# The residual of the last stage: from VectorE additions to TensorE identity products

## The edit

All nine tiles get their residual by identity products. Tile 2 joins tiles 0 and 1 ahead of the last expert's products; tiles 3 to 8 get the identity products, both experts' products and their waits in one run. The square of ScalarE and the normalisation of VectorE read PSUM for every tile, and a pair of banks is free once its tile is normalised (`s_fo`), no longer once VectorE has added (`s_x1`).

```diff
--- before.py
+++ after.py
@@ -111,7 +111,6 @@
 GR_BANKS = 2
 JOIN = NE - 2
 JOIN_BANK = (0, 6, 2, 4)
-BY_PE = (0, 1)
 PB = 4
 
 
@@ -1500,12 +1499,8 @@
             slot(NE)
 
             for t in range(NT + 1):
-                if t in BY_PE:
-                    act.wait_ge(s_down, downs(NE - 1) + t + 1)
-                    x = ps[:, JOIN_BANK[t]:JOIN_BANK[t] + 2, :]
-                else:
-                    act.wait_ge(s_x1, 2 * (NT + 1) + t + 1 - len(BY_PE))
-                    x = x1[0:rows(t), t].rearrange("p (c n) -> p c n", c=2)
+                act.wait_ge(s_down, downs(NE - 1) + t + 1)
+                x = ps[0:rows(t), JOIN_BANK[t % 4]:JOIN_BANK[t % 4] + 2, :]
                 if t:
                     act.wait_ge(s_fs, t)
                 act.activation(gt[0:rows(t)], x, ACT.Square, accum_out=ss[0:rows(t), 16 + t:17 + t]).then_inc(s_fs, 1)
@@ -2296,25 +2291,15 @@
             when_overflow(dve, overflow)
             slot(NE)
 
-            def joined(t):
-                r = rows(t)
-                dve.wait_ge(y_in[t][0], y_in[t][1] + 16)
-                dve.wait_ge(s_down, downs(NE - 1) + t + 1)
-                b = JOIN_BANK[t % 4]
-                x = x1[0:r, t].rearrange("p (c n) -> p c n", c=2)
-                dve.tensor_tensor(x, ps[0:r, b:b + 2, :], x, ALU.add).then_inc(s_x1, 1)
-
             def final(t):
                 r = rows(t)
                 rooted("f", t)
                 out, gain = [v.rearrange("p (c n) -> p c n", c=2) for v in (x1[0:r, t], gbc[0:r])]
-                x = ps[:, JOIN_BANK[t]:JOIN_BANK[t] + 2, :] if t in BY_PE else out
+                x = ps[0:r, JOIN_BANK[t % 4]:JOIN_BANK[t % 4] + 2, :]
                 dve.scalar_tensor_tensor(out, x, rst[0:r, 16 + t:17 + t], gain, ALU.mult, ALU.mult).then_inc(s_fo, 1)
 
             dve.wait_ge(s_g1, 48)
             for t in range(NT + 3):
-                if t <= NT and t not in BY_PE:
-                    joined(t)
                 if 1 <= t <= NT + 1:
                     dve.wait_ge(s_fs, t)
                     mean("f", t - 1, D)
@@ -2894,25 +2879,24 @@
                 r, b = rows(t), JOIN_BANK[t % 4]
                 for half in range(2):
                     cs = slice(512 * half, 512 * half + 512)
-                    if i == 0 and t in BY_PE:
-                        pe.matmul(ps[:, b + half, :], ident[:], x1[:, t, cs], start=True, stop=False)
+                    if i == 0:
+                        pe.matmul(ps[0:r, b + half, :], ident[0:r, 0:r], x1[0:r, t, cs], start=True, stop=False)
                     for lo in range(2):
                         ins = pe.matmul(ps[0:r, b + half, :], oneh_t[i][:, t, 0:r], ysp[i][:, lo, cs],
-                                        start=i + lo == 0 and t not in BY_PE, stop=i + lo == 2)
+                                        start=False, stop=i + lo == 2)
                 return ins
 
             pe.wait_ge(s_rs1, 4)
-            for t in BY_PE:
+            for t in range(3):
                 pe.wait_ge(y_in[t][0], y_in[t][1] + 16)
                 join(t, 0)
             pe.wait_ge(s_ya, y_reads(NE - 1))
             pe.wait_ge(s_yv, y_reads(NE - 1))
             for t in range(NT + 1):
-                if t - 4 in BY_PE:
-                    pe.wait_ge(s_fo, t - 3)
-                elif t >= 4:
-                    pe.wait_ge(s_x1, 2 * (NT + 1) + t - 3 - len(BY_PE))
-                if t not in BY_PE:
+                if t >= 3:
+                    pe.wait_ge(y_in[t][0], y_in[t][1] + 16)
+                    if t >= 4:
+                        pe.wait_ge(s_fo, t - 3)
                     join(t, 0)
                 join(t, 1).then_inc(s_down, 1)
```

## What the kernel has to compute

```python
x = x + mix @ w_out
x = x + hier_moe(rmsnorm(x, norm2), ...)
y_prompt = rmsnorm(xp, norm_f_g)      # 1024 x 1024
y_sample = rmsnorm(xs, norm_f_g)      #    8 x 1024

def rmsnorm(x, g):
    y = x * rsqrt(mean(x * x, axis=-1) + EPS)
    return y * g
```

## The kernel as it stood

| | |
|---|---|
| time, median of three runs (lowest to highest) | 917.7 us (916.82 to 920.81) |
| profiled execution, its own time | 914.89 us |
| span of that execution | 913.1 us |
| TensorE (PE) busy in the span | 788.1 us, 86% |
| VectorE (DVE) busy | 561.8 us, 62% |
| ScalarE (ACT) busy | 444.9 us, 49% |
| GpSimd (POOL) busy | 249.2 us, 27% |
| from 895 to 900 us: TensorE, VectorE busy, granted TensorE clock | 4.52 us, 5.00 us, 1.00 |
| from 900 to 905 us: the same | 3.15 us, 5.00 us, 1.00 |

### Profiler output for the unedited kernel

How to read it: one execution, slowest core, us unless ns; L and a number is a source line. 1 busy time by engine, 2 the same in 40 slices (tenths; PEclk the granted TensorE clock), 3 DMA queues, 4 the chain that set the end, 5 groups by cost and what they waited for, 6 DMA issues and landing times. The chain is left out here.

```text
span 913.1 us, 16430 instructions
## 1 busy us (share of the span) xinstructions
PE 788.1 (86%) x6255; PEld 494.6 (54%) x6255; DVE 561.8 (62%) x921; ACT 444.9 (49%) x855; POOL 249.2 (27%) x170
## 2 busy tenths in 40 slices
PE   3999979959899989976999998882389999998785
PEld 2766634335546644423566665441277787676551
DVE  6643569775444632248688875245675677787748
ACT  5432012557662412236467675234435757777733
POOL 2112987721134000002001000000424453532204
PEclk8999989979999999997999999986579999999998
DMA  9415795501031368881011101153596989999864
GB/s 310 102 50 151 234 300 183 194 0 47 1 99 47 93 224 256 258 279 69 25 70 70 71 24 47 47 209 129 190 312 222 293 259 302 304 338 342 233 207 186
DMA packets 98691, 154.70 MB, mean 169 GB/s; under 512 B 13573, under 2 KB 63301, under 8 KB 98610
## 3 DMA queue, kind: packets, MB, share of 16 engines
q1 hardware_dynamic: 91266, 132.97, 43.8%
q0 software_dynamic: 5728, 16.94, 7.3%
q10 hardware_dynamic: 1616, 3.70, 1.1%
HBM read 128.97 MB, written 27.48 MB: 171 GB/s over the span
## 5 line engine op out<-in xcount | busy, mean ns | idle before, releaser
L912 POOL TENSOR_TENSOR kv<-kv,gt 128x1024 f32<-128x1024 f32 x32 | 80.6, 2540 | 50.3 <-DMA kv<-in_cache_k 50.2
L2329 PE MATMUL ps<-hT_reg,w_reg 128*128 128x344 f16 x288 | 90.1, 313 | 3.5 <-DVE hT_reg L1564 3.5
L2330 PE MATMUL ps<-hT_reg,w_reg 128*128 128x344 f16 x288 | 89.9, 312 | 0.0
L2331 PE MATMUL ps<-hT_reg,w_reg 128*128 128x344 f16 x288 | 89.9, 312 | 0.0
L940 POOL TENSOR_TENSOR rst<-rst,neghalf 128x1 f32<-128x1 f32 (+3 forms) x27 | 24.8, 918 | 225.9 <-DVE rst L1861 225.9
L980 POOL DMA_INDIRECT sum_scratch<-kv,dest x23 | 59.4, 2583 | 89.9 <-DMA sum_scratch<-kv,dest 78.3
L2329 PE MATMUL ps<-w_reg,hT_reg 128*128 128x512 f16 x192 | 73.1, 381 | 1.9 <-ACT kv L1161 1.9
L2330 PE MATMUL ps<-w_reg,hT_reg 128*128 128x512 f16 x192 | 73.0, 380 | 0.0
L2331 PE MATMUL ps<-w_reg,hT_reg 128*128 128x512 f16 x192 | 72.9, 380 | 0.0
L1880 DVE TENSOR_REDUCE mxs<-ps 128x1 f32<-128x640 f32 (+7 forms) x48 | 45.7, 952 | 29.9 <-PE ps L2688 29.8
L2329 PE MATMUL ps<-hT_reg,dg_reg 128*128 128x128 f16 (+5 forms) x256 | 54.1, 238 | 2.0 <-DVE hT_reg L2157 2.0
(11 more groups left out here) (429 smaller groups left out, 2085.6 us busy)
## 6 DMA issues: line engine op xcount, KB each, us to landing
kv<-in_cache_k SPq DMA_DIRECT2D x64, 256.0 KB, 3.4
w_reg<-in_w_gate SPq DMA_DIRECT2D x16, 1024.0 KB
w_reg<-in_w_up SPq DMA_DIRECT2D x16, 1024.0 KB
w_reg<-in_w_down SPq DMA_DIRECT2D x16, 1024.0 KB, 14.8
w_reg<-in_w_in SPq DMA_DIRECT2D x12, 1024.0 KB, 6.6
mix_reg<-in_cache_v SPq DMA_DIRECT2D x32, 256.0 KB, 3.0
kv<-in_cache_v SPq DMA_DIRECT2D x32, 256.0 KB, 3.0
mix_reg<-in_x_prompt SPq DMA_DIRECT2D x8, 512.0 KB, 8.5
```

Source lines behind the costliest of these rows:

```text
L912: pool.tensor_tensor(pg, pg, qbc[:, b % 2].unsqueeze(1).to_broadcast([P, 2, 512]), ALU.mult).then_inc(s_kq, 1)
L2329: pe.matmul(out, lh, rh, start=start, stop=False)
L2330: pe.matmul(out, lh, rl, start=False, stop=False)
L2331: return pe.matmul(out, ll, rh, start=False, stop=stop)
```

## Timing with the edit

Change in run time: +0.66%.

The changed kernel takes 923.28 us (median of 13 runs, 918.08 to 926.48) against 918.53 us for the kernel before (13 runs, 913.54 to 920.92). The ratio is 1.0066, with a 95% interval of 1.0044 to 1.0088: slower, by 4 to 8 us.

What follows compares the result with a forecast made beforehand. TensorE was to bound the last stage at 3.45 us per tile: last square 6.8 us later, tail cut from 4.1 to about 3.2 us, net about 5.9 us later, giving 923.6 us (921.0 to 926.5).

Steps and rivals of the forecast that it cites:

- The main cause: Last stage: the bottleneck moves from VectorE, 2.38 us per tile, to TensorE, 3.4 to 3.5 us per whole tile.
- Moving the third tile's early products ahead of the second halves: TensorE, last stage: 2.58 us of products move ahead, so second halves start at 889.9 instead of 887.34 and end at 892.5.
- Six whole tiles of 3.45 us: TensorE, after the second halves: six tiles run until 913.2 us, so the last square starts 6.8 us later.
- The step that missed: Last square to end of last normalisation: one root and one normalisation left, about 3.2 us instead of 4.1 us.
- The bank waits: TensorE's waits for a free bank are met early, since VectorE has only 1.24 us per tile.
- The sum: Last stage: last square 6.8 us later, with a shorter tail, net about 5.9 us later.
- The way to the other side: Identity products overlap neighbours, 0.65 us each: tile 3.0 us, end 2 us later, about 920 us; within 0.5% given 0.19.

## Afterwards

### Why the prediction was right in its main cause, and where one step missed

**The main cause: the fp32 identity products make TensorE the slowest engine of the last stage.** It was predicted that VectorE's pace of 2.38 us per tile gives way to a slower one of TensorE, 3.4 to 3.5 us, and this holds. In the changed kernel an identity product of 512 columns holds TensorE for 0.85 us where an fp16 product of the same columns takes 0.22 us. A tile with two of them and eight fp16 products comes every 3.44 us, where VectorE's addition and normalisation paced the kernel before at 2.38 us. So the kernel went from 918.53 to 923.28 us, 1.0066 of the time before (1.0044 to 1.0088). With the identity products cut to 16 bits, and all else of the change kept, a tile came every 2.17 us and the kernel took 913.09 us (0.9947 of the kernel before, 0.9917 to 0.9977). With the fp32 products added to the kernel before, and its additions and its release of banks kept, the additions spread to 3.44 us and the time rose to 929.1 us (1.0148, 1.0088 to 1.0208). So the price of the identity products decides whether the change gains or loses.

The Trainium skill, page "FP8 and Floating Point Precision", section "TensorE Precision Notes", says that a true fp32 product takes four passes through the array. The trace agrees: 0.85 us is 3.9 times 0.22 us, and the bf16 identity product took 0.23 us.

**Moving the third tile's early products ahead of the second halves.** The early products of a tile are its identity products and those of the last but one expert; its second half is the last expert's products. By the prediction's sum the second halves of three tiles start 7.7 us after the first identity product (889.9 against 882.17) and end 2.6 us later. Measured: 7.74 us (884.16 to 891.90) and 2.59 us (to 894.49). Right.

**Six whole tiles of 3.45 us.** By this step of the sum the last square starts 6.8 us later; measured from the first identity product it starts 7.1 us later (31.56 us against 24.45 us). Tiles 3 to 7 kept the step. The missing 0.3 us is in the tile of 8 tokens: from its first identity product to its last four products it took 2.85 us (911.80 to 914.65) where the tiles ahead of it took 2.58 us (894.49 to 897.07).

**The step that missed: that only one root and one normalisation are left in the tail, about 3.2 us.** The tail is the time from the start of the last square to the end of the last normalisation. One root was left, but two normalisations were still queued (2.45 us for both), and the tail was 3.66 us. The distance between tiles could not separate them: VectorE's loop waits for the next tile's square before it normalises a tile. The root of tile 7 was there at 913.82, but its normalisation began at 916.93, after the square of tile 8 that started at 915.72. The prediction had also read the old loop as normalising the tile before the one that it adds; it normalised the tile two before. With the order turned round, so that each tile is normalised right after its own root, the tail was 3.21 us, the figure forecast. The step was taken from durations; the order of instructions on the engine had to be read beside them. What did shorten the tail, from 4.14 to 3.66 us, is for the most part that tile 7's normalisation no longer waits for its root: before, it stood 0.34 us for it.

**The bank waits.** It was predicted that TensorE finds its banks free in time. This held: the first bank to be used again was free at 896.65 us, when tile 0 was normalised, and tile 4 took it at 897.93. In the version with 16-bit identity products, at 2.17 us per tile, that release came late once, by 0.15 us.

**The sum.** The prediction had the end of the last normalisation 5.9 us later; in the two profiles the stage grew by 6.6 us, the difference being the tail (0.46 us) and the last tile (0.3 us). That the forecast of 923.6 us and the median of 923.28 us lie so close is partly chance: the forecast added 5.9 us to 917.7 us, while the medians of 13 runs are 4.75 us apart from 918.53 us, single runs of one kernel scatter by several microseconds, and the interval of the ratio allows 4 to 8 us.

The way to the other side that the prediction named, identity products that overlap their neighbours at 0.65 us each, did not appear: every one with 128 tokens took 0.85 to 0.86 us.

### What to carry to other kernels

Ahead of moving an elementwise addition onto TensorE as an identity product, price it at the operand's type from a trace and add it to that engine's whole step: here two fp32 products per tile cost 1.7 us and replaced an addition of 1.22 us on an engine that paced the tiles at 2.38 us, and the step became 3.44 us. Relieving the engine that sets the pace helps only as far as the engine that takes the work stays below the old step; with identity products of about a quarter of the price, which left out the lower 16 bits of the residual, the same move took 0.5% off the time here. For the tail of a pipeline read the program order of the engine beside the durations.

### What the runs showed of the hardware that was not expected

A product with 8 rows is not cheaper: the identity product of the 8-token tile, 8 by 8 weights and 512 columns, held TensorE for 0.95 us (911.80 to 912.75), where one with 128 rows took 0.85 us. The 0.1 us seems to belong to the change of the weights' shape and not to the product, for it stands at every such change in these traces. The kernel before has no identity product in that tile, but goes over to weights of 8 columns there, and four fp16 products, else followed after 0.86 us by the next four, took 0.96 us:

```profile
899.44 1.03 PE L2900 MATMUL ps<-kv,dg_reg 128*128 128x512 f16 x4
900.30 1.03 PE L2900 MATMUL ps<-kv,hT_reg 128*128 128x512 f16 x4
901.26 1.03 PE L2900 MATMUL ps<-kv,dg_reg 128*8 128x512 f16 x4
```

That the shape is the cause was not tested by itself.

GpSimd's roots became quicker, though nothing in them was changed. In the kernel before, the timeline of VectorE and GpSimd shows:

```profile
894.64 1.27 DVE L2312 SCALAR_TENSOR_TENSOR dg_reg<-ps,rst,gbc 128x1024 f32<-128x1024 f32 x1
...
894.81 0.54 POOL L940 TENSOR_TENSOR rst<-rst,neghalf 128x1 f32<-128x1 f32 x1 [1.84 <-DVE rst L1861]
...
897.03 1.28 DVE L2312 SCALAR_TENSOR_TENSOR dg_reg<-dg_reg,rst,gbc 128x1024 f32<-128x1024 f32 x1
...
897.19 1.51 POOL L940 TENSOR_TENSOR rst<-rst,neghalf 128x1 f32<-128x1 f32 x1 [1.84 <-DVE rst L1861]
...
899.58 1.51 POOL L940 TENSOR_TENSOR rst<-rst,neghalf 128x1 f32<-128x1 f32 x1 [0.87 <-DVE rst L1861]
```

and in the changed kernel:

```profile
899.51 0.54 POOL L939 TENSOR_TENSOR rst<-rst,neghalf 128x1 f32<-128x1 f32 x1 [2.17 <-DVE rst L1856]
...
902.95 0.54 POOL L939 TENSOR_TENSOR rst<-rst,neghalf 128x1 f32<-128x1 f32 x1 [2.90 <-DVE rst L1856]
```

Before, the root at 894.81 ran beside a normalisation that read PSUM, and took 0.54 us; those at 897.19 and 899.58 ran beside normalisations that read both the tile and the gain from SBUF, and took 1.51 us. After the change every normalisation reads its tile from PSUM, and the roots shown take 0.54 us. The Trainium skill, page "SBUF — State Buffer", section "SBUF: two separate sides", says that a VectorE instruction with two SBUF inputs and a GpSimd instruction that reads SBUF exclude one another on a shared pair of ports. The trace agrees: 0.97 us lie between the two durations, within the 1.27 us of one normalisation, and the root at 897.19 ended at 898.70, after the normalisation that ran from 897.03 to 898.31. It set the pace of neither kernel. But the 0.34 us for which the kernel before waited in its tail were for such a root, beside the normalisation of the tile ahead: the last two roots took 2.04 us together.
